# Latent attention: a group's last queries beside its first attention steps, the next group's first keys beside its last ones

## The edit

The projections of a group become generators that all three engines step through. Group 0 makes two query tiles, all keys and values, and one more query tile ahead of its attention; the last three query tiles, and the turn that is still due, stand beside its attention steps 0 to 3. A later group makes its first four key-and-value tiles beside steps 24 to 27 of the attention ahead of it, and then two query tiles, the last two key-and-value tiles and one query tile between the two attentions. Query tiles come in the order in which the attention reads them. The values have two places, for even and odd groups. The projections keep to fixed banks: queries in 4 and 6, keys in 0 and 2, turned queries in 7, turned keys in 1 and 3. The weights of the next group are split at steps 5 and 7, and the first unit of the output projection at step 5 of the last group. Beside the last four steps of the last group, the first four of the output's eight split parts are made.

```diff
--- before.py
+++ after.py
         self.at = body
-        self.mla_v = place("mla_v", [P, T, 4, LV])
+        v_odd = place("mla_v", [P, T, 4, LV])
...
+
+        v_even = [self.view(f"mla_v_even{i}", [P, 3, 4, LV], self.hx_at - 4 * UNIT * 4 + (2 - slot + i) * UNIT * 4 + 1152 * 4) for i in range(2)]
+        self.mla_v = [[v_even[t // 3][:, t % 3, :, :] for t in range(T)], [v_odd[:, t, :, :] for t in range(T)]]
...
         for g in range(4):
-            bank["uq", g] = turn.take(T)
-            for t in range(T - 1):
-                bank["turn", g, "uq", t] = turn.take()[0]
-            bank["ukv", g] = turn.take(T)
-            bank["turn", g, "uq", T - 1] = turn.take()[0]
-            for t in range(T):
-                bank["turn", g, "ukv", t] = turn.take()[0]
+            bank["uq", g], bank["ukv", g] = [6, 4, 6, 4, 6, 6], [0, 2, 0, 2, 0, 2]
+        turn = Turn(range(8))
...
-    def group_tiles(self):
-        return [(name, t) for name in ("uq", "ukv") for t in range(T)]
+
+    Q_ORDER = (0, 4, 1, 5, 2, 3)
+    FIRST, AHEAD = 4, 3
+
+    def group_tiles(self, g):
+
+        keys, queries = [("ukv", j) for j in range(T)], [("uq", j) for j in range(T)]
+        if g == 0:
+            return queries[:2] + keys + queries[2:]
+        return keys[:self.FIRST] + queries[:2] + keys[self.FIRST:] + queries[2:]
+
+    def tile_of(self, name, j):
+        return self.Q_ORDER[j] if name == "uq" else j
+
+    def turn_bank(self, name, j):
+        return 7 if name == "uq" else 1 + 2 * (j % 2)
+
+    def group_steps(self, group, g):
+
+        done = self.FIRST if g else 0
+        for _ in range(2 * T - self.AHEAD - done):
+            next(group)
 
     def pe_group(self, q, g):
         S, late = self.S, None
+        product = {}
         for name, src, w in (("uq", self.cq, 384), ("ukv", self.ckv, 512)):
-            norm = "cq" if name == "uq" else "ckv"
-            for end, t in self.pe_tokens(q, (name, g), [(f"{name}.{g}", 0)], [(src, t) for t in range(T)], w, self.bank[name, g],
-                                         (lambda t: [(S.mla_act, (g, "uq", t))]) if name == "uq" else (lambda t: [(S.mla_v, (g, t))]),
-                                         self.need_norm(q, norm)):
-                if late:
-                    self.pe_group_turn(q, g, *late)
-                late = (name, t)
+            emptied = (lambda j: [(S.mla_act, (g, "uq", self.Q_ORDER[j]))]) if name == "uq" else (lambda j: [(S.mla_v, (g, j))])
+            product[name] = self.pe_tokens(q, (name, g), [(f"{name}.{g}", 0)], [(src, self.tile_of(name, j)) for j in range(T)], w,
+                                           self.bank[name, g], emptied, self.need_norm(q, "cq" if name == "uq" else "ckv"))
+        for name, j in self.group_tiles(g):
+            next(product[name])
+            if late:
+                self.pe_group_turn(q, g, *late)
+            late = (name, j)
+            yield
         self.pe_group_turn(q, g, *late)
-
-    def pe_group_turn(self, q, g, name, t):
-        S, b = self.S, self.bank["turn", g, name, t]
-        z = self.mla_tok[t % 2]
+        yield
+
+    def pe_group_turn(self, q, g, name, j):
+        S, b, t = self.S, self.turn_bank(name, j), self.tile_of(name, j)
+        z = self.mla_tok[self.group_tiles(g).index((name, j)) % 2]
         if name == "ukv":
             q.wait_ge(S.mla_v, (g, t))
...
-    def token_free(self, q, g, name, t):
-
-        n = (T if name == "ukv" else 0) + t - 2
-        if n >= 0:
-            q.wait_ge(self.S.turned, (g, "ukv" if n >= T else "uq", n % T))
-        elif g:
-            q.wait_ge(self.S.turned, (g - 1, "ukv", n % T))
+    def token_free(self, q, g, n):
+
+        if n < 2 and g == 0:
+            return
+        before, i = (g, n - 2) if n >= 2 else (g - 1, 2 * T + n - 2)
+        name, j = self.group_tiles(before)[i]
+        q.wait_ge(self.S.turned, (before, name, self.tile_of(name, j)))
...
     def act_group(self, q, g):
         S, late = self.S, None
-        if g == 0:
-            q.wait_ge(S.rope_key, T - 1)
-        for name in ("uq", "ukv"):
-            for end, t in self.act_units(q, [f"{name}.{g}"], T):
-                z = self.mla_tok[t % 2]
-                bank = self.ps[:, self.bank[name, g][t], :]
-                q.wait_ge(*self.made((name, g), t))
-                self.token_free(q, g, name, t)
-                if name == "uq":
-                    q.e.activation(z[:, :, :], bank[:, 0:384].rearrange("p (h d) -> p h d", h=4), ACT.Copy).then_inc(*S.mla_act.of((g, "uq", t)))
-                else:
-                    b4 = bank.rearrange("p (h d) -> p h d", h=4)
-                    q.e.activation(z[:, :, 0:NOPE], b4[:, :, 0:NOPE], ACT.Copy).then_inc(*S.mla_act.of((g, "ukv", t)))
-                if late:
-                    self.act_group_turn(q, g, *late)
-                late = (name, t)
+        for n, (name, j) in enumerate(self.group_tiles(g)):
+            z, t = self.mla_tok[n % 2], self.tile_of(name, j)
+            bank = self.ps[:, self.bank[name, g][j], :]
+            if g == 0 and n == 0:
+                q.wait_ge(S.rope_key, T - 1)
+                self.act_split(q)
+            q.wait_ge(*self.made((name, g), j))
+            self.token_free(q, g, n)
+            if name == "uq":
+                q.e.activation(z[:, :, :], bank[:, 0:384].rearrange("p (h d) -> p h d", h=4), ACT.Copy).then_inc(*S.mla_act.of((g, "uq", t)))
+            else:
+                b4 = bank.rearrange("p (h d) -> p h d", h=4)
+                q.e.activation(z[:, :, 0:NOPE], b4[:, :, 0:NOPE], ACT.Copy).then_inc(*S.mla_act.of((g, "ukv", t)))
+            if late:
+                self.act_group_turn(q, g, *late)
+            late = (name, j)
+            yield
         self.act_group_turn(q, g, *late)
+        yield
...
-    def act_group_turn(self, q, g, name, t):
-        S, b = self.S, self.bank["turn", g, name, t]
+    def act_group_turn(self, q, g, name, j):
+        S, b, t = self.S, self.turn_bank(name, j), self.tile_of(name, j)
...
     def dve_group(self, q, g):
         S, late = self.S, None
...
-                    if g:
-                        q.wait_ge(S.mla_values, (g - 1, len(self.PAIRED) - 1))
-                    q.e.tensor_copy(self.mla_v[:, t, :, :], b4[:, :, NOPE:]).then_inc(*S.mla_v.of((g, t)))
...
+                q.e.tensor_copy(self.mla_v[g % 2][t], b4[:, :, NOPE:]).then_inc(*S.mla_v.of((g, t)))
...
-    def pe_mla_attention(self, q, g):
+    def beside_attention(self, s, own, following):
+
+        if s <= self.AHEAD:
+            next(own)
+        if s >= len(self.ALL) and following:
+            next(following)
+
+    def pe_mla_attention(self, q, g, own, following):
...
             if s >= 5 and s % 2:
                 self.pe_mla_values(q, g, (s - 5) // 2)
+            self.beside_attention(s, own, following)
...
-                last = q.e.matmul(self.ps[c * LV:(c + 1) * LV, b, 0:P], self.mla_v[:, k0 // P + j, 2 * p + c, :],
+                last = q.e.matmul(self.ps[c * LV:(c + 1) * LV, b, 0:P], self.mla_v[g % 2][k0 // P + j][:, 2 * p + c, :],
...
-    def act_mla_attention(self, q, g):
+    def act_mla_attention(self, q, g, own, following):
         n = len(self.ALL)
         for s in range(n + 4):
             if 3 <= s < n + 3:
                 self.act_mla_turn(q, g, s - 3)
             if s < n:
                 self.act_mla_exp(q, g, s)
+            self.beside_attention(s, own, following)
+            if s == 5 or s == 7 and g < 3:
+                self.act_split(q)
...
-    def dve_mla_attention(self, q, g):
+    def dve_mla_attention(self, q, g, own, following):
...
+            if s < n + 4:
+                self.beside_attention(s, own, following)
+            if s == 5 or s == 7 and g < 3:
+                self.dve_split(q)
...
-    def act_mla_output(self, q):
+    def act_output_upper(self, q):
+
         S = self.S
         for k in range(KT):
             q.wait_ge(S.mla_scores, (3, len(self.ALL) - 1))
             q.wait_ge(S.mla_out, (k // 2, T * (k % 2) + T - 1))
             q.e.activation(self.mla_oT.hi[:, k, :], self.mla_gate[:, k, :], ACT.Copy).then_inc(*S.turned_hi.of(k))
+            yield
+
+    def dve_output_lower(self, q):
+        S = self.S
+        for k in range(KT):
+            q.wait_ge(S.turned_hi, k)
+            q.e.tensor_tensor(self.mla_oT.lo[:, k, :], self.mla_gate[:, k, :], self.mla_oT.hi[:, k, :].bitcast(F32),
+                              ALU.subtract).then_inc(*S.turned_lo.of(k))
+            yield
+
+    def act_mla_output(self, q, upper):
+        S = self.S
+        for _ in upper:
+            pass
         for g in range(2):
             for end, t in self.act_units(q, self.halves(f"mla_o{g}"), T):
                 if end:
...
-    def dve_mla_output(self, q):
+    def dve_mla_output(self, q, lower):
         S, n = self.S, 0
-        for k in range(KT):
-            q.wait_ge(S.turned_hi, k)
```

(51 more changed lines are left out.)

## The program it belongs to

```python
def mla_mixer(hc, hx, row, col, w_in, q_norm_g, w_uq, kv_norm_g, w_ukv, w_out):
    def project(h, rotate):
        b, n, _ = h.shape
        cq, ckv, kr, gate = split_last(h @ w_in, (MLA_Q_RANK, MLA_KV_RANK, MLA_ROPE, MLA_WIDTH))
        q = (rms_norm_2(cq, q_norm_g) @ w_uq).reshape(b, n, MLA_HEADS, MLA_NOPE + MLA_ROPE)
        kv = (rms_norm_2(ckv, kv_norm_g) @ w_ukv).reshape(b, n, MLA_HEADS, MLA_NOPE + MLA_V)
        q_nope, q_rope = q[..., :MLA_NOPE], q[..., MLA_NOPE:]
        k_nope, v = kv[..., :MLA_NOPE], kv[..., MLA_NOPE:]
        kr = kr[:, :, None, :]
        if rotate:
            q_rope = axial_rope(q_rope, row, col)
            kr = axial_rope(kr, row, col)
        k = jnp.concatenate([k_nope, jnp.broadcast_to(kr, (b, n, MLA_HEADS, MLA_ROPE))], axis=-1)
        q = jnp.concatenate([q_nope, q_rope], axis=-1)
        return q, k, v, gate

    qc, kc, vc, gc = project(hc, False)
    qx, kx, vx, gx = project(hx, True)
    oc = attention_blocks(qc, kc, vc)
    ox = attention_blocks(qx, jnp.concatenate([kc, kx], axis=1), jnp.concatenate([vc, vx], axis=1))

    def out(o, gate):
        b, n = gate.shape[:2]
        return (o.reshape(b, n, MLA_WIDTH) * jax.nn.silu(gate)) @ w_out

    return out(oc, gc), out(ox, gx)
```

## Baseline

| what | value |
|---|---|
| median of 3 runs | 2551.33 us |
| the profiled execution's own time | 2550.95 us |
| its span in the trace | 2549.2 us |
| TensorE matmul, busy | 2408.2 us, 94% of the span |
| VectorE, ScalarE, GpSimd, busy | 50%, 40%, 14% |
| mean granted TensorE clock | 0.975 |
| TensorE on the chain that ended last | 81% of the span |

### Profiler output for the unedited kernel

One profiled execution on the slowest core, in us unless ns is written; L12 is line 12 of the kernel. 1 busy time (PEld: TensorE's weight loads), 2 busy tenths in 40 slices (PEclk: granted clock), 3 DMA queues, 4 the chain that ended last, 5 costly groups with the idle time before them and its releaser, 6 DMA issues.

```text
span 2549.2 us, 31396 instructions
## 1 busy us (share of the span) xinstructions
PE 2408.2 (94%) x12615; PEld 1929.2 (76%) x12615; DVE 1276.2 (50%) x2559; ACT 1016.7 (40%) x1841; POOL 367.0 (14%) x429
## 2 busy tenths in 40 slices
PE   7999999999999999999999999899999989899767
PEld 6767778877778867777887777698777777688546
DVE  4454665444344455556443443623565655462584
ACT  3344333433232244423332331543555552273662
POOL 1012000000001012100100001500422343001230
PEclk9999999999999999999999999899999999899888
DMA  4212223333432322222434334121000103122001
GB/s 160 84 58 75 83 75 99 108 121 127 158 123 100 96 71 71 75 79 75 141 100 149 127 122 174 44 76 36 1 19 26 34 1 113 28 90 77 33 9 50
DMA packets 104865, 209.38 MB, mean 82 GB/s; under 512 B 11225, under 2 KB 18280, under 8 KB 104592
## 3 DMA queue, kind: packets, MB, share of 16 engines
q1 hardware_dynamic: 92736, 168.31, 19.7%
q0 software_dynamic: 11984, 39.06, 4.6%
HBM read 205.21 MB, written 2.15 MB: 81 GB/s over the span
## 4 chain that ended last, share of the span: by engine, by line
PE 81%; DVE 10%; ACT 6%; issue 2%; POOL 1%; DMA 1%; SPq 0%; DVEq 0%; ACTq 0%; POOLq 0%
PE ps L737 23%; PE ps L739 22%; PE ps L738 22%; PE ps L2578 2%; DVE w_lo L710 2%; PE ps L2595 2%; ACT w_hi L699 1%; PE ps L2034 1%; PE ps L1316 1%; PE ps L1338 1%; ACT gla_Qt L3161 1%; PE ps L2462 1%; PE ps L1689 1%; PE ps L1326 1%; PE ps L907 1%
## 5 line engine op out<-in xcount | busy, mean ns | idle before, releaser
L710 DVE TENSOR_TENSOR w_lo<-w_stage,w_hi 128x1024 fp32r<-128x1024 f32 (+4 forms) x328 | 376.8, 1191 | 534.3 <-ACT w_hi L699 531.9
L699 ACT ACTIVATE w_hi<-w_stage 128x1024 fp32r<-128x1024 f32 (+4 forms) x328 | 313.4, 1004 | 454.0 <-PE ps L739 454.0
L737 PE MATMUL ps<-hx_hi,w_hi 128*128 128x512 f32 (+2 forms) x1080 | 427.9, 396 | 2.7 <-DVE hx_lo L872 2.7
L738 PE MATMUL ps<-hx_lo,w_hi 128*128 128x512 f32 (+2 forms) x1080 | 415.9, 385 | 0.0
L739 PE MATMUL ps<-hx_hi,w_lo 128*128 128x512 f32 (+2 forms) x1080 | 415.6, 385 | 0.0
L737 PEld LDWEIGHTS ps<-hx_hi,w_hi 128*128 128x128 f32 (+1 forms) x1080 | 202.1, 187 | 59.5 <-issue 18.9
L739 PEld LDWEIGHTS ps<-hx_hi,w_lo 128*128 128x128 f32 (+1 forms) x1080 | 202.2, 187 | 42.9
L738 PEld LDWEIGHTS ps<-hx_lo,w_hi 128*128 128x128 f32 (+1 forms) x1080 | 202.4, 187 | 40.9 <-issue 1.4
L737 PE MATMUL ps<-w_hi,hx_hi 128*128 128x512 f32 (+1 forms) x512 | 206.5, 403 | 0.0
L737 PE MATMUL ps<-w_hi,hidden_hi 128*128 128x512 f32 x512 | 203.1, 397 | 0.0
L739 PE MATMUL ps<-w_hi,hidden_lo 128*128 128x512 f32 x512 | 200.1, 391 | 0.0
(11 more groups left out here) (469 smaller groups left out, 4222.6 us busy)
## 6 DMA issues: line engine op xcount, KB each, us to landing
w_stage<-in_w_ff SPq DMA_DIRECT2D x64, 1024.0 KB, 5.4
w_stage<-in_w_in SPq DMA_DIRECT2D x44, 1024.0 KB, 5.0
ada_stage<-in_ada_w POOLq DMA_DIRECT2D x24, 1024.0 KB, 5.6
w_stage<-in_gla_w_in SPq DMA_DIRECT2D x12, 1024.0 KB, 5.1
w_stage<-in_w_out SPq DMA_DIRECT2D x8, 1024.0 KB, 5.0
w_stage<-in_mla_w_in SPq DMA_DIRECT2D x6, 1024.0 KB, 5.2
w_stage<-in_w_proj_att SPq DMA_DIRECT2D x4, 1024.0 KB, 5.2
w_stage<-in_w_proj_mlstm SPq DMA_DIRECT2D x4, 1024.0 KB, 5.1
```

The costliest lines, as they stand in the source:

```text
L699: q.e.activation(hi[:, k, :], self.staged(i)[:, k, :], ACT.Copy).then_inc(*S.w_hi.of(part))
L710: q.e.tensor_tensor(lo[:, k, :], self.staged(i)[:, k, :], hi[:, k, :].bitcast(F32), ALU.subtract).then_inc(*S.w_lo.of(part))
L737: e.matmul(out, a[0], b[0], start=start, stop=False)
L738: e.matmul(out, a[0], b[1], start=False, stop=False)
```

## Expected

TensorE was taken to bound the kernel, busy 312 us of the latent attention's 342 us. From 2551.3 us, minus 12 us idle time, minus 7 us clock, plus 3.5 us for splits: about 2535 us, range 2521 to 2549 us.

## On the chip

The edit hardly moved the run time (+0.15%).

The change made the kernel slower by a little: 2554.41 us, the median of 20 runs (2551.61 to 2557.14), against 2549.99 us in 20 runs of the kernel before (2548.47 to 2554.20). The ratio is 1.0015, with a 95% interval of 1.0009 to 1.0021.

A forecast was written before the change was run, and what follows sets the result against it.

The forecast's parts named there:

- The gaps that were to be filled: TensorE's idle gaps at attention starts, attention ends and before the output: work needing no attention result fills them, saving 12 us.
- wait for exponentials: At attention starts, the first score products wait 5.4 us in all; the last query tiles placed between them save 4 us.
- wait for copied probabilities at the end of an attention: The last transposes wait 5.5 us; the next group's first keys fill this in all but the last group, saving 4 us.
- wait ahead of the output: The 4.0 us wait for the output's lower parts nearly goes, as four parts are made beside the last steps: 4 us.
- The weight splits inside the attention: Seven weight splits move into steady attention, on ScalarE and VectorE: charged 0.5 us each, 3.5 us in all.
- about two steps of slack: Slack assumed in the softmax chain, which includes ScalarE and VectorE; the reason for charging only 0.5 us per split.
- The query tiles beside the first steps: Last query tiles stand between an attention's first score products: counted as filling 4 us of waits, with no charge in the sum.
- the strongest way to slower: The queries' single transpose bank and VectorE's fuller first steps hold TensorE about 2 us per step; clock stays low; about 2560 us.
- The keys' lower part: Before the first scores, TensorE's 5.6 us wait stays, because the last keys are still turned right before them.
- The clock: Low granted clock at four attention starts costs about 13.6 us; half, 7 us, comes back, with the keys' wait still there.

## Review

### Why the prediction was wrong

The prediction was 2535 us, with a range of 2521 to 2549 us and 84% for faster by over 0.2%; the kernel took 2554.41 us, 0.15% slower than before, where the prediction gave 8% to an outcome within 0.2%. The step that failed is the price of the new work in the queues of ScalarE and VectorE: too low for the weight splits, and nothing for the query tiles. The cause of the outcome is an exchange of waits on TensorE, with the clock no better for it. In the stage that the change touches, from the first query product of group 0 to the last output product, the waits that went were worth 16.3 us and the waits that came 21.9 us; the time lost at the lower of the clock's two levels (half of the time spent there) fell from 18.8 to 17.1 us; and the stage grew from 408.9 to 412.3 us. In the terms of the prediction's sum: the filled gaps gave 16.3 us where it had 12, the clock 1.7 us where it had 7, the splits cost 9.6 us where it had 3.5, and 12.3 us of waits stand where it had nothing, 10.2 us for the query tiles and 2.1 us more for the keys' lower part. These figures are read from one trace of each kernel and come to 3.9 us of loss; the stage grew by 3.5 us. Two small edits show where the gain was lost: with a second bank for the last turned query the changed kernel took 2545.5 us, with VectorE's half of a weight split one step behind ScalarE's 2547.0 us, and with both 2542.3 us, 0.39% faster than before.

Point by point:

- **The gaps that were to be filled.** The mechanism was right. The prediction counted 4 us of the wait for exponentials, 4 us of the wait for copied probabilities at the end of an attention, and 4 us of the wait ahead of the output. At the start of an attention the exponentials are not waited for any more (5.4 us); the end of an attention gives 1.42 us in each of three groups, 4.3 us, a size that was partly luck: of the row of 5.5 us from which the prediction took it, only 0.73 us in each group stands at the end, the rest stands inside the attention and stayed, and the other 0.69 us came from the wait at the last product with the values, which it did not count. The output gives 2.8 us. Waits of 3.2 us for the values' copies and 0.6 us for token tiles, which the prediction left out, went too.
- **The weight splits inside the attention.** The prediction charged 0.5 us for each of seven, 3.5 us, because the softmax chain (scores, maximum, exponential, division, turn) "has about two steps of slack". It showed no row for this slack, and this step failed: they cost 9.6 us of gaps, 1.3 to 1.9 us for each. A part of this is not how far ahead the probabilities are, but how long one queue stands still: VectorE's half was placed in the same step as ScalarE's, so that VectorE waited up to 1.72 us for it, and the next maximum waited behind both. It is not a matter of the start of an attention either: with the splits at steps 12 and 16 in place of 5 and 7 the gaps in a group were 1.42, 0.38 and 1.82 us, and the kernel took 2562.2 us; with all query tiles made ahead of the attention the gaps behind the splits stayed, and the kernel took 2553.0 us. One step between the two halves took 3.0 us of idle time away; the rest stayed with the work itself.
- **The query tiles beside the first steps.** The prediction counted only what they fill and put their own cost at nothing; this is the largest miss. Their copies, rotations and splits on ScalarE and VectorE stand in the same queues as the maxima and exponentials, and each delays the next: at step 3 of every group TensorE waits 2.10 us until VectorE has emptied the one bank of the turned queries, 8.4 us in all, and another 1.8 us until ScalarE has emptied a product's bank. The prediction named this as the strongest way to slower, at every one of those steps and 2560 us; it came at one step in each group. With a second bank for the last turned tile the wait fell to 1.42 us and other waits grew, so the bank was only the last link, and the order in the two queues is the chain behind it.
- **The keys' lower part.** The prediction said that the 5.6 us stay. They became 7.7 us: a query tile's rotation now stands on VectorE ahead of the last keys' split. This is read from the trace; no run took it away by itself. With all query tiles made ahead of the attention this wait was gone, but that edit moved the other tiles too.
- **The clock.** The prediction let half of 13.6 us come back, 7 us, although the keys' wait stays. It was 1.7 us. Each start of an attention has two long gaps now (1.93 and 2.10 us) where it had one of 1.41 us and two shorter ones, and the trace shows the clock going to the lower level nine times, each time within 0.9 us of the end of a long gap: for 3.41 us at each of these two in every group, and for 6.83 us at the gap of 1.63 us of the last group's split. The size of the prize was no mistake: with the second bank and the later half of the split together the clock's cost fell to 1.7 us, although the stage idles 4.4 us more than before the change.

What stays open is when exactly the clock falls. With the second bank it stayed up at the second group's start behind a gap of 1.92 us, where in the changed kernel it fell; with the later half of the split it stayed up at the second group's start behind gaps of 1.93 and 2.10 us, and fell at the first and the third behind much the same gaps; with the splits at steps 12 and 16 the start of the second group, too, kept 1.00 through both gaps. That the second bank's gain is the clock is shown: the idle time of the stage did not fall (36.4 us against 35.6 us), and the clock's cost fell from 17.1 to 5.1 us. That one long gap less is the reason is only likely.

### What to carry to other kernels

Work that fills an idle engine also takes its place in the queues of the engines that copy and split for it: follow one filled step through every queue before counting the gap as won. When two engines make one thing in turn, put the second's part later in its queue than the first's, or the second stands still with everything behind it. Where the granted clock falls behind short gaps, count the time at the lower level beside the idle time: here one edit made the kernel 9 us faster without any less idle time.

### What the runs showed of the hardware

A rotation on VectorE takes longer beside GpSimd's division. The instructions of the rotation's first line in the changed kernel (count: shortest, median and longest in ns, first and last start, forms):

```profile
L2399 DVE TENSOR_TENSOR axial_swapped<-mla_token_tile,constant_columns x64: 176/184/649, 1769.4 to 2055.5; 128x32 f32<-128x32 f32 x64
```

In the second group the four of a tile took 0.53 us at 1880.56 us, and 0.95 us at 1883.87 us, where GpSimd's division of a 128x768 tile ran from 1883.01 to 1884.47 us: the first of them took 649 ns and ended 48 ns after the division. It is the same in all four groups. Before the change, where no division ran beside a rotation, the longest took 194 ns. With VectorE's half of the split a step later, the 128x384 part of it took 1.82 us on average in place of 0.55 us, and the division beside it 2.30 us in place of 1.47 us. VectorE's copies from PSUM (the tiles named `ps`), 0.40 to 0.43 us, did not change beside a division. So a part of the 2.10 us wait, an estimated 0.4 to 0.5 us (649 ns less 184 ns), goes with the division, which nothing in the program orders against the rotation; no run moved the division away. The Trainium skill, "SBUF — State Buffer", section "SBUF: two separate sides", says that VectorE and GpSimd share one pair of ports as an exclusive lock, which an instruction of VectorE with two inputs in SBUF needs and holds to its end; the trace agrees, with 649 ns in place of 184 ns.

The clock can stay up through idle time of this size. With the second bank and the later half of the split TensorE idled 5.27 us in the 20 us at the start of the second group and was granted 1.00; before the change it idled 3.18 us in 20 us at the same place and was granted 0.83.
